# A one-layer DeltaNet / sliding-window / PEER block on eight cores: VectorE alone makes the low parts, and 76 of 256 weight blocks are multiplied unsplit in float32

## The diff under test

VectorE makes every low part that is left, and takes over `gate_early`; GpSimd has no work any more behind the two branches. The units in NATIVE, that is 9, 11, ... 95 of u (44 units) and 131, 135, ... 255 of v (32 units), get neither a high nor a low part: TensorE waits for their DMA alone and multiplies the raw float32 unit with the unsplit left-hand side, `h2T` or `W`, in two matmuls in place of six. For that `h2T` moves to a place where nothing overwrites it. The ring of five high buffers now counts split units only.

```diff
+NATIVE = (*range(9, 97, 2), *range(131, 256, 4))
-        h2T = at("h2T", [P, DC, P], O + 176.125)
+        h2T = at("h2T", [P, DC, P], 1)
...
+        def is_split(n):
+            return n not in NATIVE
         def high_of(n):
-            return high_part[:, n % HIGHS]
+            return high_part[:, split_count(n) % HIGHS]
...
-            for n in range(UNITS):
-                if not on_vector(n):
-                    part_low(n)
-                j = n - AHEAD - 4 * (EARLY - 1)
-                if 0 <= j < G_STEPS:
-                    gate_early(j)
...
             def part_ready(n):
-                if on_vector(n):
-                    pe.wait_ge(low_dve, sum(on_vector(i) for i in range(n + 1)))
+                if is_split(n):
+                    pe.wait_ge(low_dve, split_count(n + 1))
                 else:
-                    pe.wait_ge(low_pool, sum(not on_vector(i) for i in range(n + 1)))
+                    pe.wait_ge(slot_in[slot[n]], 16 * loads[n])
...
+                        else:
+                            mm = pe.matmul(ps[:, bank, :], h2T[:, k], raw_of(n)[:, i], start=(k == 0), stop=(k == DC - 1))
...
+                    else:
+                        mm = pe.matmul(ps[:, 2 + half, :], W[:, i2], raw_of(n)[:, half], start=(i2 == 0), stop=(i2 == NK - 1))
...
             def high(n):
+                if not is_split(n):
+                    return
                 act.wait_ge(slot_in[slot[n]], 16 * loads[n])
-                if n >= HIGHS:
-                    act.wait_ge(slot_used, n - HIGHS + 1)
+                if split_count(n) >= HIGHS:
+                    act.wait_ge(slot_used, split_units[split_count(n) - HIGHS] + 1)
...
             for j in range(G_STEPS):
                 lows_to(4 * (EARLY - 1) + AHEAD + j + 1)
                 if j + 2 < G_STEPS:
                     hots(j + 2)
+                if j:
+                    gate_early(j - 1)
+            gate_early(G_STEPS - 1)
```

More of the change, by code:

```diff
@@ L298, in block_kernel @@
         q_mm, q_copied, s_mm, s_copied = sem("q_mm"), sem("q_copied"), sem("s_mm"), sem("s_copied")
-        part_high, low_dve, low_pool, slot_used = sem("part_high"), sem("low_dve"), sem("low_pool"), sem("slot_used")
+        part_high, low_dve, slot_used = sem("part_high"), sem("low_dve"), sem("slot_used")
         gelu_done, at_mm, at_copied, w_done = sem("gelu_done"), sem("at_mm"), sem("at_copied"), sem("w_done")
@@ L355, in low_of, with split_count @@
             return low_part[slot[n]][:]
+        def is_split(n):
+            return n not in NATIVE
+        def split_count(n):
+            return sum(is_split(i) for i in range(n))
+        split_units = [n for n in range(UNITS) if is_split(n)]
         def high_of(n):
-            return high_part[:, n % HIGHS]
-        def on_vector(n):
-            return n % 2 == 0
+            return high_part[:, split_count(n) % HIGHS]
         @block.sync
@@ L922, in u_group @@
                         k = 2 * (n % 4) + i
-                        mm = exact3(ps[:, bank, :], h2hi[:, k], h2lo[:, k], high_of(n)[:, i], low_of(n)[:, i],
-                                    k == 0, k == DC - 1)
+                        if is_split(n):
+                            mm = exact3(ps[:, bank, :], h2hi[:, k], h2lo[:, k], high_of(n)[:, i], low_of(n)[:, i],
+                                        k == 0, k == DC - 1)
+                        else:
+                            mm = pe.matmul(ps[:, bank, :], h2T[:, k], raw_of(n)[:, i], start=(k == 0), stop=(k == DC - 1))
                     mm.then_inc(slot_used, 1)
@@ L964, in _ @@
                 for half in range(2):
-                    mm = exact3(ps[:, 2 + half, :], wthi[:, g % 3, i2 % 4], wtlo[:, g % 3, i2 % 4],
-                                high_of(n)[:, half], low_of(n)[:, half], i2 == 0, i2 == NK - 1)
+                    if is_split(n):
+                        mm = exact3(ps[:, 2 + half, :], wthi[:, g % 3, i2 % 4], wtlo[:, g % 3, i2 % 4],
+                                    high_of(n)[:, half], low_of(n)[:, half], i2 == 0, i2 == NK - 1)
+                    else:
+                        mm = pe.matmul(ps[:, 2 + half, :], W[:, i2], raw_of(n)[:, half], start=(i2 == 0), stop=(i2 == NK - 1))
                 mm.then_inc(slot_used, 1)
@@ L1563, in lows @@
                 for _ in range(n):
-                    while not on_vector(done[0]):
+                    while not is_split(done[0]):
                         done[0] += 1
                     i = done[0]
-                    dve.wait_ge(part_high, i + 1)
+                    dve.wait_ge(part_high, split_count(i + 1))
                     dve.tensor_tensor(low_of(i), raw_of(i), high_of(i).bitcast(F32), ALU.subtract).then_inc(low_dve, 1)
@@ L1572, in lows_to @@
                 while done[0] < unit:
-                    if on_vector(done[0]):
+                    if is_split(done[0]):
                         lows(1)
@@ L1636, in _ @@
                 choose(which, sif4[:, :, which, :])
-            lows_to(4 * (EARLY - 5))
+            lows_to(4 * (EARLY - 5) + 3)
             dve.wait_ge(cv_exp, 1)
@@ L1664, in _, with gate_early @@
             hots(1)
+            def gate_early(j):
+                dve.wait_ge(gate_copy, j + 1)
+                if j == 0:
+                    dve.wait_ge(at_copied, EARLY)
+                x = W[:, 0:4 * EARLY, 4 * j:4 * j + 4].rearrange("p e t -> p t e")
+                dve.tensor_tensor(x, x, gate[j % 2][:, :, 0:4 * EARLY], ALU.mult).then_inc(gate_mul, 1)
             for j in range(G_STEPS):
```

## What the kernel has to compute

```
q = (xb @ w_q).reshape(128, 8, 2, 128)
s = einsum('thpd,hpnd->thpn', q, sub_keys);  sv, si = top_k(s, 16)
cand = sv[:, :, 0, :, None] + sv[:, :, 1, None, :]
cv, ci = top_k(cand.reshape(128, 8, 256), 16)
e = i1 * 128 + i2                       # 16,384 experts
gate = softmax(cv)
act = gelu(einsum('thkd,td->thk', u_emb[e], xb))
out = einsum('thk,thkd->td', gate * act, v_emb[e])
```

## The kernel as it stood

| | us |
|---|---|
| median of 3 runs (1057.42 to 1064.6) | 1058.96 |
| the profiled execution, slowest core | 1057.83 |
| its span, core 3, first to last instruction | 1056.0 |
| spans of the eight cores | 1043.4 to 1056.0 |
| busy: TensorE / VectorE / ScalarE / GpSimd | 882.4 / 778.4 / 528.1 / 541.0 |
| read from HBM by one core | 203.53 MB |

### Its profile

One profiled execution on the slowest core, in us unless ns is written; L12 is line 12 of the kernel. 1 busy time (PEld: TensorE's weight loads), 2 busy tenths in 40 slices (PEclk: granted clock), 3 DMA queues, 4 the chain that ended last, 5 costly groups with the idle time before them and its releaser, 6 DMA issues.

```text
span 1056.0 us, 12024 instructions; the slowest of 8 cores (1043.4 to 1056.0 us)
## 1 busy us (share of the span) xinstructions
PE 882.4 (84%) x4489; PEld 691.4 (65%) x4489; DVE 778.4 (74%) x964; ACT 528.1 (50%) x813; POOL 541.0 (51%) x256
## 2 busy tenths in 40 slices
PE   6098999988989899879977886777998887888884
PEld 2086778568979797369755665666776664656563
DVE  2897765048768733214999999999798985799996
ACT  4145112864544333124856665456676556666663
POOL 0160000069188270003977665656797775678783
PEclk9599999999999999889989899888898999999998
DMA  8930169122525440994988784444699998989980
GB/s 254 313 108 1 40 194 296 68 63 80 141 81 159 141 159 10 319 333 136 315 260 270 220 254 138 130 149 139 190 321 317 235 229 267 269 312 289 257 277 24
DMA packets 62958, 204.85 MB, mean 194 GB/s; under 512 B 5298, under 2 KB 10034, under 8 KB 61748
## 3 DMA queue, kind: packets, MB, share of 16 engines
q1 hardware_dynamic: 62900, 204.08, 63.4%
HBM read 203.53 MB, written 0.52 MB: 193 GB/s over the span
## 4 chain that ended last, share of the span: by engine, by line
DVE 46%; PE 33%; DMA 13%; ACT 4%; POOL 2%; issue 1%; SPq 0%; DVEq 0%; ACTq 0%
DVE low_part L1568 17%; PE ps L661 10%; DMA raw<-in_v 9%; DVE hot L1659 8%; DVE wtlo L1677 3%; PE ps L561 3%; PE ps L667 3%; PE ps L562 3%; PE ps L563 3%; DMA ada<-in_adaT 3%; PE ps L873 3%; DVE hot L1655 2%; PE ps L828 1%; PE ps L859 1%; DVE XH L1280 1%
## 5 line engine op out<-in xcount | busy, mean ns | idle before, releaser
L535 POOL TENSOR_TENSOR low_part<-raw,high_part 128x1024 fp32r<-128x1024 f32 x128 | 367.0, 2877 | 192.2 <-ACT high_part L1210 192.1
L1210 ACT ACTIVATE high_part<-raw 128x1024 fp32r<-128x1024 f32 x256 | 270.1, 1060 | 151.5 <-PE ps L563 87.0
L1568 DVE TENSOR_TENSOR low_part<-raw,high_part 128x1024 fp32r<-128x1024 f32 x128 | 258.9, 2041 | 45.5 <-ACT high_part L1210 45.3
L561 PE MATMUL ps<-high_part,wthi 128*128 128x512 f32 x256 | 109.8, 429 | 45.1 <-DVE low_part L1568 30.0
L561 PE MATMUL ps<-high_part,h2hi 128*128 128x512 f32 x256 | 114.0, 445 | 22.0 <-DVE low_part L1568 20.1
L563 PE MATMUL ps<-high_part,h2lo 128*128 128x512 f32 x256 | 106.4, 415 | 0.0
L562 PE MATMUL ps<-low_part,h2hi 128*128 128x512 f32 x256 | 106.3, 415 | 0.0
L562 PE MATMUL ps<-low_part,wthi 128*128 128x512 f32 x256 | 103.0, 402 | 0.0
L563 PE MATMUL ps<-high_part,wtlo 128*128 128x512 f32 x256 | 102.7, 401 | 0.0
L561 PEld LDWEIGHTS ps<-high_part,wthi 128*128 128x128 f32 x256 | 49.5, 194 | 81.0 <-issue 36.9
L1677 DVE TENSOR_TENSOR wtlo<-W,wthi 128x512 fp32r<-128x512 f32 x32 | 82.8, 2590 | 6.1 <-ACT wthi L1244 6.1
(11 more groups left out here) (301 smaller groups left out, 1688.5 us busy)
## 6 DMA issues: line engine op xcount, KB each, us to landing
raw<-in_u SPq DMA_DIRECT2D x128, 512.0 KB, 6.9
raw<-in_v SPq DMA_DIRECT2D x128, 512.0 KB, 22.6
XH<-in_adaT SPq DMA_DIRECT2D x32, 512.0 KB, 5.1
wg<-in_w_own SPq DMA_DIRECT2D x4, 2048.0 KB, 10.7
wq<-in_w_q SPq DMA_DIRECT2D x2, 4096.0 KB, 36.5
ada<-in_adaT SPq DMA_DIRECT2D x3, 2048.0 KB, 22.6
XH<-in_xT SPq DMA_DIRECT2D x2, 2048.0 KB, 15.0
wraw<-in_w_kv SPq DMA_DIRECT2D x4, 1024.0 KB, 17.9
```

Source lines behind the costliest of these rows:

```text
L535: pool.tensor_tensor(low_of(n), raw_of(n), high_of(n).bitcast(F32), ALU.subtract).then_inc(low_pool, 1)
L561: pe.matmul(o, wh, xh, start=start, stop=False)
L1210: act.activation(high_of(n).rearrange("p a n -> p (a n)"), raw_of(n).rearrange("p a n -> p (a n)"), ACT.Copy).then_inc(part_high, 1)
L1568: dve.tensor_tensor(low_of(i), raw_of(i), high_of(i).bitcast(F32), ALU.subtract).then_inc(low_dve, 1)
```

## Forecast, written ahead of the run

No single engine bounds the kernel, so each stage was read by itself. Savings of 18 us (selection), 30 (gate steps) and 9.5 (end) make 57 off the profiled 1057.8 us, giving 1001; range 966 to 1036.

## Timing with the edit

Change in run time: -5.0%.

The changed kernel takes 1019.8 us (median of 10 runs, 1000.7 to 1029.1), the kernel before beside it 1059.4: ratio 0.950, 95% interval 0.945 to 0.954. The profiled execution took 1008.3 us, its slowest core, 1, spans 1006.5. The ratio is that of the fast runs alone: three of the ten of the changed kernel (1000.7 to 1008.0), the others being over 1.5% above the fastest or longer on one die at a lower clock; by the two medians it would be 0.963, and where too few runs of a kernel are fast, no ratio is given. In every run above 1015 us the slowest core had a mean clock of 0.925 to 0.935, where most cores have about 0.96.

A forecast was written before the change was run, and what follows sets the result against it.

The forecast's parts named there:

- The number: Whole kernel: 1001 us, by itself 985 to 1018 with chance 0.55; range 966 to 1036.
- long gate steps: Rival, gate steps: `gate_early` at 1.22 us gives 1022 us, or steps staying at 3.84 us give 1031; chance 0.13.
- VectorE's time is inflated by GpSimd: Selection and gate steps: VectorE's operations wait for GpSimd's accesses; low parts would fall from 2.03 to about 1.2 us.
- The unsplit unit, 1.72 us: TensorE: two float32 matmul steps of 0.86 us against 1.38 us split, 0.34 us more for each of 76 units.
- Selection, 18 us saved, 112.4 to the first gates: Units 0 to 63: TensorE becomes the bound, unit 64 starts at 606 instead of 623.96 us.
- The rival on the clock: Rival, v stage: TensorE falls to 1.2 GHz, at worst 1144 us for the kernel; chance 0.04.
- Gate steps, 2.9 us: Gate steps: VectorE's 2.75 us plus 0.15 for waits, instead of 3.84; 32 steps in 93 us, 30 us saved.
- Late u, 56.6 us: Late u, all split: VectorE's 48 us fit inside TensorE's 52, so the stage keeps its 56.6 us.
- The v stage, unchanged 285 us from unit 96 to the last landing: v: the DMA queue is full, 1.95 us (269 GB/s) a unit, so these 285 us only begin earlier.
- The end, 9.5 us saved: End of v: TensorE ends 4 us behind the last landing instead of 13.5.
- The rule on pitch: v's rows 512 KiB apart: the page's 207 GB/s would mean 324 us for v and 1072 for the kernel; set aside.

The follow-up runs named there:

- e4_no_pool_low: The kernel before with the low parts of the odd units, GpSimd's, left out and missing from the output; nothing else changed: ratio 0.931.
- e6_v_half: The changed kernel with only the first half of each v unit loaded, rounded and subtracted, TensorE's work whole: 972.7 us, ratio 0.916.
- e5b_before_contig: The kernel before with v laid out unit by unit, rows of a unit as neighbours: 1051.7 us, ratio 0.989.
- e5_v_contig: The changed kernel with v laid out unit by unit, a unit's rows as neighbours instead of 512 KiB apart: 982.8 us, ratio 0.927.
- e10_after_again: The changed kernel itself, run once more beside others on a third chip: 1021.0 us, ratio 0.965.
- e7_placed: The changed kernel with unsplit units at 5, 7, ... 49 and 65, 67, ... 95 only, none in v: median 1019.0 us, no ratio.
- e8_placed_contig: The changed kernel with v laid out unit by unit and unsplit units at 5, 7, ... 49 and 65, 67, ... 95 only: 978.1 us, ratio 0.927.
- e9_pool_gate_contig: The changed kernel with v unit by unit, unsplit units at 5 to 49 and 65 to 95 (odd), `gate_early` on GpSimd: 973.2 us, no ratio.

## Looking back

### Why the prediction was right, and where it missed

*The number:* the median, 1019.8 us, is 19 above the forecast of 1001 and just above the 985 to 1018 that went with its mechanism. It is inside the range of 966 to 1036 by luck: that side was left open for long gate steps, which didn't come. The best runs, 1000.7 to 1008, agree with the forecast. On core 3 that agreement is partly made of terms that offset each other: unit 0 starts 4.5 us later than predicted, v's issues end 9.2 us sooner.

*VectorE's time is inflated by GpSimd:* right, and shown by `e4_no_pool_low`. Low parts went from 2.03 to 1.22 us, one-hot operations from 0.72 to 0.34 (the 0.28 of the prediction is the distance between their starts).

*The unsplit unit, 1.72 us:* right. v's TensorE work came to 188 us in `e6_v_half`, 187 predicted.

*Selection, 18 us saved, 112.4 to the first gates:* right on the six cores at 1.00, which take 112.2. On cores 0 and 1 the stage takes 129.3, and only 2 us are saved. This is the step that failed: it took the granted clock as given. The rival on the clock named 1.2 GHz in v; what came was 0.81, between the two levels of 1.2 and 2.4 GHz, in the selection. Before, that had cost nothing, since VectorE was the bound (`e5b_before_contig`, 126.9 us at 0.80). The change makes TensorE the bound there, and so exposes it: 17 us on a core that is hit. In the profiled run it turned core 1 into the slowest; the slowest of the six others is core 7, with 996.0.

*Gate steps, 2.9 us:* right as a sum, from two terms that were off against each other by 0.07 us each. Start to start, as the prediction counted the one-hot rows and the low part, `gate_early` costs 0.62 us where 0.55 was taken (core 5):

```profile
641.71 0.73 DVE L1669 TENSOR_TENSOR W<-W,gate 128x256 f32<-128x256 f32 x1
642.34 1.22 DVE L1565 TENSOR_TENSOR low_part<-raw,high_part 128x1024 fp32r<-128x1024 f32 x1
643.47 0.69 DVE L1652 TENSOR_TENSOR hot<-iota,rT 128x512 f32<-128x512 f32 x1
```

So 1.63 + 0.62 + 0.57 = 2.82 us, and 0.08 are left of the 0.15 for waits. By its record the strided `gate_early` lasts 0.72 us, 0.3 above the contiguous operation of the earlier trace rows.

*Late u, 56.6 us:* missed. It took 50.5 us (690.7 to 741.2, core 5). The stage before had ended in a wait of 4.2 us for a low part, and TensorE now waits for none: 49.0 of 49 us busy. It changes nothing in the sum, as v's DMAs absorb it.

*The v stage, unchanged 285 us from unit 96 to the last landing:* the mechanism is right, by `e5_v_contig` and `e6_v_half` together; that the 285 us don't shrink holds only for this layout. The size was 9 us too long on core 3 (last issue after 259.3 in place of 268.5 us). The eight cores show 251 to 266 us, before 256 to 269, and the changed kernel in `e10_after_again` 244 to 270. So part of the 9 us may have been the pace of the low parts, but that isn't shown: cores and chips differ by more.

*The end, 9.5 us saved:* the last issue comes 22.5 us before TensorE's end on core 3, 29.8 before: 7.3 saved. The last landing takes 16.3 us there as before, and TensorE ends 6.2 us behind it, where 4 were predicted; on core 5 it is 4.6, behind a landing of 20.0.

*The rule on pitch:* I weighed it and set it aside, since v came above its 207 GB/s in every stretch. The Trainium skill ("DMA: Bandwidth & Descriptors", the table row on HBM row pitch at large powers of two) was right in direction: from rows 512 KiB apart v came at 243 to 319 GB/s, from neighbouring rows at 329 to 340. Its figure of 207, taken on copies between tensors in HBM, was seen in no stretch of 40 us. A rule whose figure doesn't fit can still name the bound, and here it named a saving of some 30 us.

### What to carry to other kernels

When one engine's operations of one shape take very different times in different stages, look who else works there, and take that work out before moving it: here the 44 unsplit units of u did it alone. When a change hands the bound to TensorE, read its granted clock on every core and price the stage at the lower value too; a clock that cost nothing before is then on the path. When DMAs bound, try the layout of the source before anything on the engines: here it shortened v by some 30 us, the placement of the unsplit units and `gate_early` by 6 and 2.

### What the hardware showed that I had not expected

*A third granted clock, in pairs of cores.* Core 0 and core 2 of one die in the same execution of the change, the first in its lower state:

```profile
500.00:600.00 100.00, 97.68 (x307) 62.46 (x306) 82.84 (x236) 42.58 (x54) 0.00 (x0) 0.81 0.95 267
```

```profile
500.00:600.00 100.00, 97.33 (x358) 61.38 (x359) 82.72 (x203) 46.35 (x63) 0.00 (x0) 1.00 0.94 299
```

Equally busy, TensorE gets through 307 records on one and 358 on the other. Granted 0.81 in place of 1.00, the whole stage takes 129.3 us in place of 112.2, 15% more. The Trainium skill ("TensorE: Matmul & The Clock Gate", Part 1, the note on the peak-current limiter) has 13/16 of the full clock, and for a whole die. The level agrees with the trace; that the whole die takes it does not, as cores 2 and 3 stay at 1.00. In the profiled runs of `e5_v_contig`, `e7_placed`, `e8_placed_contig`, `e9_pool_gate_contig` and `e10_after_again` all eight cores had it in the selection.

*GpSimd's company has a price for each operation.* A one-hot operation takes 0.34 us on average alone, 0.50 beside `gate_early` on GpSimd (1.5 us each), and 0.72 beside its low parts as well.

*And not for every kind.* In the kernel before, core 3, GpSimd makes low parts from 567.7 to 583 us and none around 592:

```profile
567.67 15.30 POOL L535 TENSOR_TENSOR low_part<-raw,high_part 128x1024 fp32r<-128x1024 f32 x4 [4.34 <-ACT high_part L1210]
...
572.91 4.50 DVE L1629 TENSOR_TENSOR eqa<-eqa,sif 128x2048 f32<-128x2048 f32 x1
...
580.64 2.27 DVE L1632 TENSOR_REDUCE pick<-eqa 128x128 f32<-128x2048 f32 x1
...
591.67 2.28 DVE L1629 TENSOR_TENSOR eqa<-eqa,sif 128x2048 f32<-128x2048 f32 x1
```

Beside them an operation on two inputs takes 4.50 us in place of 2.28, but the reduction of 128x2048 keeps its 2.27, as in the changed kernel, where GpSimd is idle. `MAX8` of 128x128 takes 0.28 us in both kernels' selections too. What makes the kinds differ is not shown here.

*All eight cores streaming at once* still got 329 to 340 GB/s each when their rows were neighbours.
